# Gate projection as a stage of its own with seven products per 2 by 2 block, Fourier output pieces inside the attention steps

## What was changed

The gate projection leaves the attention steps. It becomes a stage before the queries' projection, in which each of 8 column tiles takes seven products of 128x512 with an inner size of 512 (12 matmuls each, 56 products) in place of eight. Its weights are combined on VectorE (`ga_sum`) and split (`ga_part`); four combinations of the activations (`Th`, `Tl`) are formed beside the Fourier stage; outputs are copied or added (`gate_copy`, `gate_sum`) and stored.

The Fourier result is kept as plain float32 (`Yr`), stored to DRAM (`y_d`, 2 MB), loaded again after the last values' projection (`Yb`) and split there. Its output projection is done in 32 half pieces of 6 matmuls, one behind each attention step. Both halves' queries, keys and values are projected first, and all 32 attention steps run in one loop: scores of step i, transposes of head 0 of step i-1, values of step i-2, transposes of head 1 of step i-1, half a Fourier piece. The transposed probabilities are double buffered, and ScalarE copies all of head 0's, VectorE the larger part of head 1's.

```diff
+        y_d = nc.dram_tensor("y_scratch", [P, 4, T], F, kind="Internal").ap()
...
-        fob = [sa("fo0", 14), sa("fo1", 15)]
-        ya = at("ya", [P, 4, T], F, SA + 8 * 4096)
+        fob = [at(f"fo{i}", [P, 512], F, H_(3) + 2048 * i) for i in range(2)]
+        ya = at("ya", [P, 4, T], F, H_(8))
...
+        Th = {x: at(f"Th{x}", [P, 4, 512], R, o) for x, o in ((5, S_(2)), (6, S_(6)), (7, R1A + 24576), (4, S_(10)))}
+        Tl = {x: at(f"Tl{x}", [P, 4, 512], R, o) for x, o in ((5, S_(0)), (6, S_(4)), (7, R1A + 16384), (4, S_(8)))}
+        Tr = {x: at(f"Tr{x}", [P, 4, 512], F, o) for x, o in ((5, S_(10)), (6, S_(4)), (7, R1A + 16384), (4, S_(8)))}
+        Tlow = at("Tlow", [P, 4, 512], F, R1A + 24576)
+        gst = [[at(f"gst{b}{n}", [P, 512], F, S_(12 + 2 * b) + 2048 * n) for n in range(4)] for b in range(2)]
+        gwb, gvb = [at(f"gwb{b}", [P, 512], F, R1A + 2048 * b) for b in range(2)], at("gvb", [P, 512], F, R1A + 4096)
...
+        G0 = len(WT)
         for half in range(2):
             for c0 in (512, 1024, 1536):
                 WT += [cols256(w_in2, c0 + 256 * half, 0), cols256(w_in2, c0 + 256 * half, 512)]
-            WT += [cols128(w_gate, 1024 * half + 128 * m) for m in range(8)]
+        WT += [cols256(w_fo, 128 * m, 0) for m in range(0, 8, 2)]
         WT += [cols256(w_ao, 128 * m, 0) for m in range(0, 8, 2)]
         WT += [cols128(w_o2, 128 * m) for m in range(8)]
...
+        SEQG = [(x, 0) for x in (1, 5, 6, 2, 7)]
+        for q in range(1, 8):
+            SEQG += [(1, q), (5, q), (4, q - 1), (6, q), (3, q - 1), (2, q), (7, q)]
+        SEQG += [(4, 7), (3, 7)]
+        NG = len(SEQG)
+        GSTEP = {x: s for s, x in enumerate(SEQG)}
+        GOUT = {2: (0, 0, 0), 7: (1, 1, 1), 4: (2, 1, 0), 3: (3, 0, 1)}
...
+            def gate_product(s):
+
+                x, q = SEQG[s]
+                if x == 1:
+                    PS["gpair", q] = q % 2, filled[q % 2]
+                    filled[q % 2] += 1
+                    if q < 2:
+                        empty(*PS["gpair", q])
+                    else:
+                        pe.wait_ge(S("gate_copy").at(GSTEP[4, q - 2]))
+                elif x == 5 and q >= 2:
+                    pe.wait_ge(S("gc_sum").at(4 * (q - 2) + 3))
+                elif x == 2:
+                    PS["gother", q] = 2, filled[2]
+                    filled[2] += 1
+                    if q < 2:
+                        empty(*PS["gother", q])
+                    else:
+                        pe.wait_ge(S("gc_sum").at(4 * (q - 2)))
+                elif x in (6, 7, 4):
+                    pe.wait_ge(S("gate_copy").at(GSTEP[{6: 1, 7: 6, 4: 7}[x], q]))
+                elif x == 3:
+                    pe.wait_ge(S("gc_sum").at(4 * q + 1))
+                b, occ = PS["gother" if x == 2 else "gpair", q]
+                c = HALF[q % 2] if x == 2 else HALF[int(x in (3, 5))]
+                o, first = psum[b][:, c], x in (1, 2, 5)
+                key = occ, (1, 5, 6, 7, 4, 3).index(x) if x != 2 else 0
+                PS["gproduct", s] = b, key
+                h, l = (t[gring(s)][:].rearrange("p (k m) -> p k m", k=4) for t in (Ah, Al))
+                of = gate_block(x) if x < 4 else [(Th[x][:, k, :], Tl[x][:, k, :]) for k in range(4)]
+                pe.wait_ge(S("a_part_hi").at((1, s)), S("a_part_lo").at((1, s)))
+                if x > 3:
+                    pe.wait_ge(S("t_hi").at((5, 6, 7, 4).index(x)), S("t_lo").at((5, 6, 7, 4).index(x)))
+                for k, (bh, bl) in enumerate(of):
+                    e.matmul(o, h[:, k, :], bh, start=first and k == 0, stop=False, skip_group_check=not first)
+                    e.matmul(o, l[:, k, :], bh, start=False, stop=False, skip_group_check=not first)
+                    i = e.matmul(o, h[:, k, :], bl, start=False, stop=k == 3, skip_group_check=not first)
+                i.then_inc(*S("ps_full", b).tick(key))
+
+            for s in range(NG):
+                gate_product(s)
+            rings["all"][1] = 2
+
...
+            def fo_piece(p):
+
+                i, late = divmod(p, 2)
+                m, hf = divmod(i, 2)
+                if i % 4 == 0 and not late:
+                    fo_w[0] = weight(("w_fo", m), 4)
+                n, wh, wl = fo_w[0]
+                t, c, ms = psum[3][:, 512:1024], HALF[hf], slice(128 * (m % 2), 128 * (m % 2) + 128)
+                if not late:
+                    if i:
+                        pe.wait_ge(S("fo_free").at(i - 1))
+                    else:
+                        empty(3, filled[3])
+                    pe.wait_ge(S("w_hi").at(n), lo_of(n))
+                for k in ((2, 3) if late else (0, 1)):
+                    pe.wait_ge(S("fy_hi").at(k), S("fy_lo").at(k))
+                    e.matmul(t, wh[:, k, ms], Yh[:, k, c], start=k == 0, stop=False)
+                    e.matmul(t, wl[:, k, ms], Yh[:, k, c], start=False, stop=False)
+                    x = e.matmul(t, wh[:, k, ms], Yl[:, k, c], start=False, stop=k == 3)
+                if late:
+                    x.then_inc(*S("fo_full").tick(i))
+                    GL[n] = i
 
             for half in range(2):
                 nm = lambda x: (half, x)
...
-                for i in range(NP):
-                    qk(half, i)
-                    for g in gate_steps(half, i) or [None]:
-                        steps_ = iter(()) if g is None else gate(half, g)
-                        next(steps_, None)
-                        if i:
-                            tr(half, i - 1, 0)
-                        next(steps_, None)
-                        if i:
-                            tr(half, i - 1, 1)
-                        next(steps_, None)
-                        if i:
-                            pv(half, i - 1)
+            for i in range(NP):
+                qk(i)
+                if i:
+                    tr(i - 1, 0)
+                if i > 1:
+                    pv(i - 2)
+                if i:
+                    tr(i - 1, 1)
+                    fo_piece(i - 1)
+            fo_piece(NP - 1)
             rings["all"][1] = 3
 
...
+            sp.wait_ge(S("pair_late").at((1, 0)))
+            gate_quarter(1, 1)
+            sp.wait_ge(*(out_at(("chan", par, j)) for par, j in CHAN))
+            e.dma_start(y_d, Yr[:]).then_inc(*S("y_out").tick(0, 16))
+            for s in range(NG):
+                gate_step(*SEQG[s])
+                if s >= 3:
+                    gate_out(s - 3)
+            feed(G0 + 2)
+            for s in range(NG - 3, NG):
+                gate_out(s)
...
+            def fo_out(i):
+                sp.wait_ge(S("fo_free").at(i))
+                e.dma_start(fo_d[i // 2][:, HALF[i % 2]], fob[i % 2][:]).then_inc(*S("fo_out", i % 2).tick(i, 16))
 
...
+            sp.wait_ge(full_at(((1, "v"), 1)), S("y_out").at(0))
+            e.dma_start(Yb[:], y_d).then_inc(*S("y_in").tick(0, 16))
...
+            def t_hi(x):
+                n = (5, 6, 7, 4).index(x)
+                act.wait_ge(S("t_pool").at((0, 3)) if x == 5 else S("t_raw").at((n, 1)))
+                e.activation(Th[x][:], Tr[x][:], ACT.Copy).then_inc(*S("t_hi").tick(n))
...
+            def gate_copy(s):
+
+                x, q = SEQG[s]
+                if x not in (1, 6, 7, 4):
+                    return
+                act.wait_ge(gproduct_full(s), S("y_out").at(0))
+                if x == 4:
...
+            chan_out(0, 1)
+            t_hi(7)
+            chan_out(1, 1)
+            for n in range(NG + 1):
+                if n:
+                    gate_copy(n - 1)
+                if n + 3 < NG:
+                    ga_part(n + 3)
+                if n == 4:
+                    t_hi(4)
...
+            def turned(i, x):
+
+                act.wait_ge(full_at(("tr", i, x), 1))
+                if i > 1:
+                    act.wait_ge(S("o_full").at(i - 2))
                 else:
-                    act.wait_ge(S("fo_out", 0).at(6), S("fo_out", 1).at(7))
-                o, ps = pt[x], psum[2]
-                o_ = e.activation(o[:, 512:768], ps[:, 512:768], ACT.Copy)
-                if window(i)[2]:
+                    act.wait_ge(S("heads").at((2, 1, 1)), full_at(((1, ("k", 1)), "T")), *gates_out())
+                o, ps = pt[i % 2][x], psum[2]
+                c0 = 512 if x else 0
+                o_ = e.activation(o[:, c0:768], ps[:, c0:768], ACT.Copy)
...
+            def fy_hi(k):
+                act.wait_ge(S("y_in").at(0), full_at(((1, "v"), 1)))
+                e.activation(Yh[:, k, :], Yb[:, k, :], ACT.Copy).then_inc(*S("fy_hi").tick(k))
 
...
+            for i in range(NP):
+                if i > 2:
+                    o_out(i - 3)
+                if i:
+                    turned(i - 1, 0)
+                soft(i, 0)
+                if i:
+                    turned(i - 1, 1)
+                soft(i, 1)
+                if i == 0:
+                    for k in range(4):
+                        fy_hi(k)
+                elif i % 2 == 0:
```

(117 more changed lines are left out.)

497 lines of the change are left out of this document (262 added, 235 removed).

## What the kernel has to compute

```python
hx = modulate(rms_norm(x, norm1_g[l]), sh1, sc1)
fx, qx, kx, vx = split_projection(hx @ w_in[l])
qx = axial_rope(rms_norm(qx, q_norm_g[l]))
kx = axial_rope(rms_norm(kx, k_norm_g[l]))
y_four = fourier_mix(fx)
y_attn = neighbourhood_attention(qx, kx, vx, kc, vc, rpb[l])
# gated_merge:
gates = jax.nn.sigmoid(h @ w_gate)
g_f, g_a = jnp.split(gates, N_BRANCHES, axis=-1)
merged = g_f * (y_four @ w_fo) + g_a * (y_attn @ w_ao)
return merged @ w_o
```

## Where the time went without the edit

| | |
|---|---|
| median of 3 runs | 2571.37 us (2571.21 to 2572.49) |
| span of the profiled execution | 2569.7 us |
| TensorE busy | 2551.7 us (99%) |
| VectorE busy | 1753.3 us (68%) |
| ScalarE busy | 1186.7 us (46%) |
| one low part of a weight tile (L2163), mean | 1240 ns |
| VectorE's copy of transposes from PSUM, 128x512 (L2795), mean | 688 ns |
| mean granted clock of TensorE | 1.000 |

### Profiler output for the unedited kernel

How to read it: one execution, slowest core, us unless ns; L and a number is a source line. 1 busy time by engine, 2 the same in 40 slices (tenths; PEclk the granted TensorE clock), 3 DMA queues, 4 the chain that set the end, 5 groups by cost and what they waited for, 6 DMA issues and landing times.

```text
span 2569.7 us, 41859 instructions
## 1 busy us (share of the span) xinstructions
PE 2551.7 (99%) x16868; PEld 2146.6 (84%) x16868; DVE 1753.3 (68%) x2491; ACT 1186.7 (46%) x1870; POOL 208.6 (8%) x248
## 2 busy tenths in 40 slices
PE   8999999999999999999999999999999999999999
PEld 7888888887888888888989778977887888888887
DVE  7555554569999979798625664666667777778563
ACT  6454445545444443457332443344545555554331
POOL 2232222300000001022000000000000000000000
PEclk9999999999999999999999999999999999999999
DMA  4212211236777799962433221121642444497763
GB/s 160 75 51 77 66 42 35 91 111 199 239 256 250 276 372 321 342 245 85 150 106 99 72 74 51 54 74 54 237 153 93 157 148 156 148 349 257 250 221 135
DMA packets 290913, 406.66 MB, mean 158 GB/s; under 512 B 15776, under 2 KB 162720, under 8 KB 290720
## 3 DMA queue, kind: packets, MB, share of 16 engines
q1 hardware_dynamic: 276464, 352.07, 40.2%
q0 software_dynamic: 14256, 51.91, 6.0%
HBM read 314.79 MB, written 89.13 MB: 157 GB/s over the span
## 4 chain that ended last, share of the span: by engine, by line
PE 79%; DVE 2%; ACT 1%; issue 0%; DMA 0%; DVEq 0%; ACTq 0%; SPq 0%
PE ps L1006 22%; PE ps L939 7%; PE ps L937 7%; PE ps L941 7%; PE ps L609 3%; PE ps L593 3%; PE ps L596 3%; PE ps L1193 3%; PE ps L719 2%; PE ps L723 2%; PE ps L721 2%; PE ps L1194 2%; PE ps L1198 2%; PE ps L1168 1%; PE ps L1021 1%; PE ps L1147 1%
## 5 line engine op out<-in xcount | busy, mean ns | idle before, releaser
L937 PE MATMUL ps<-Bh,Ah 128*128 128x512 f32 x896 | 349.6, 390 | 1.4 <-ACT vb L1764 1.4
L939 PE MATMUL ps<-Bh,Al 128*128 128x512 f32 x896 | 348.8, 389 | 1.5 <-DVE Al L2400 1.5
L2163 DVE TENSOR_TENSOR Wlo<-Wraw,Whi 128x1024 fp32r<-128x1024 f32 x100 | 122.4, 1240 | 206.8 <-ACT Whi L1566 206.3
L941 PE MATMUL ps<-Bl,Ah 128*128 128x512 f32 x640 | 249.0, 389 | 0.0
L1786 ACT ACTIVATE ftr_h<-ftr_r 128x1024 fp32r<-128x1024 f32 x112 | 118.8, 1060 | 241.5 <-DMA ftr_r<-b_scratch 241.5
L719 PE MATMUL ps<-Whi,Hh 128*128 128x256 f32 x736 | 212.2, 288 | 0.0
L1006 PE MATMUL ps<-ftr_h,wgt_h 128*128 128x512 f32 x848 | 210.1, 390 | 0.0
L1006 PE MATMUL ps<-ftr_l,wgt_h 128*128 128x512 f32 x848 | 209.4, 389 | 0.0
L1006 PE MATMUL ps<-ftr_h,wgt_l 128*128 128x512 f32 x848 | 209.4, 389 | 0.0
L723 PE MATMUL ps<-Whi,Hl 128*128 128x256 f32 x736 | 208.2, 283 | 0.0
L721 PE MATMUL ps<-Wlo,Hh 128*128 128x256 f32 x736 | 208.2, 283 | 0.0
(11 more groups left out here) (390 smaller groups left out, 5471.7 us busy)
## 6 DMA issues: line engine op xcount, KB each, us to landing
b_scratch<-qb SPq DMA_DIRECT2D x224, 256.0 KB, 3.0
wgt_r<-in_m_w SPq DMA_DIRECT2D x112, 512.0 KB, 4.5
ftr_r<-b_scratch SPq DMA_DIRECT2D x112, 512.0 KB, 6.0
pair<-in_m_w SPq DMA_DIRECT2D x128, 256.0 KB, 3.3
Wraw<-in_w_in SPq DMA_DIRECT2D x56, 512.0 KB, 4.1
mraw<-in_w_ada POOLq DMA_DIRECT2D x48, 512.0 KB, 4.4
mraw<-in_m_w1T POOLq DMA_DIRECT2D x32, 512.0 KB, 6.4
other<-in_m_w SPq DMA_DIRECT2D x32, 512.0 KB, 5.3
```

The lines of the kernel that those rows point to most:

```text
L937: e.matmul(o, h[:, k, :], Bh[x][:, k, :], start=first and k == 0, stop=False, skip_group_check=not first)
L939: e.matmul(o, l[:, k, :], Bh[x][:, k, :], start=False, stop=False, skip_group_check=not first)
L941: i = e.matmul(o, h[:, k, :], Bl[x][:, k, :], start=False, stop=k == 3, skip_group_check=not first)
L2163: e.tensor_tensor(Wlo[n % 4][:], Wraw[n % 2][:], Whi[n % 4][:].bitcast(F), ALU.subtract).then_inc(*S("w_lo", "v").tick(n))
```

## A guess before measuring

TensorE was taken to bound the kernel where the change acts, at full granted clock. From 2571 us, 32 less work plus holes of 6, 5 and 12 gave 2562 us, range 2547 to 2582.

## Timing with the edit

The edit cost 1.2% of the run time.

The changed kernel took 2602.66 us (median of 4, 2601.18 to 2604.08) beside 2571.9 us for the kernel before: a ratio of 1.012, 95% interval [1.0106, 1.0134]. The profiled execution has a span of 2599.6 us.

The account below looks back on a forecast made before the run.

Parts of the forecast that it names:

- 23 us for holes: TensorE holes added by the change: 6 us in attention steps, 5 at the first gate copy, 12 at the first attention step.
- The saving in products: TensorE: gate pieces of 188 us become 151 us, 37 less; Fourier output rises from 43 to 48 us; net 32 us less.
- The steady steps: Attention steps without gate filler: 6 us of TensorE work each, plus 0.2 us allowed for waiting, 6 us in all.
- The strongest way to the other side: Scores-to-transposes chain limits each step at 7 us, not 6.2: adds 26 us, 2588 us; slower by over 0.2% had 0.20.
- The store of the Fourier result: Gate stage's start: the first gate copy waits for the 2 MB store, estimated at 8 us; a 5 us hole.
- The start of the attention: First attention step: load, splits and a normalization take 15 us against 4 us of TensorE work; 12 us with what follows.

## Afterwards

### Why the prediction was wrong

**Outcome.** 2562 us was forecast, faster by 9 us, in a range up to 2582; the kernel took 2602.66 us, slower by 31 us. The main cause: the change takes TensorE's filler out of the attention steps and puts new transfers and sums beside it, and TensorE then stands still in a few places for 36.5 us more (idle time 54.5 us after, 18.0 before), with the lower clock behind each, which costs about 14 us more. The forecast had allowed 23 us for holes and nothing for the clock. The largest single hole is the fetch of a weight tile that ScalarE waits for in three attention steps. With the fetch requested one step earlier and nothing else altered, the changed kernel took 2586.4 us, 16.2 us less.

**The saving in products: right in kind, too large.** The prediction took 32 us net from TensorE (37 off the gates, 5 back for the Fourier pieces). Measured: the fourth attention step took 9.99 us before (1443.43 to 1453.42 us) and 5.95 us after, a later one 10.70 and 6.66, each 4.04 us less without any wait. The new step holds a Fourier piece of 1.56 us, so a gate piece had cost 5.60 us, 179 us in all, against 153 us for the 672 products at the 0.227 us between their starts. That is 26 us, less 6.4 us for the Fourier pieces (50 us, 43.5 in a stream): about 20 us. The forecast read 5.9 us off a single step and 0.224 us off another stage; both errors point the same way. TensorE's busy time agrees: with the four repairs named under the balance below together, where the mean granted clock is 0.999, it is 18.7 us less than before.

**The steady steps: right.** It allowed 6.2 us a step with little waiting. Ordinary steps took 5.94 to 6.66 us, 6.3 us on average, and TensorE waited for nothing in them. The strongest way to the other side that it named, a softmax chain that limits each step to 7 us and costs 26 us, did not happen. The kernel became slower by another road.

**The weight fetch: missing.** No term of the sum stood for the weight tiles of the attention's stage. The diff shows that the Fourier output's weights are now fetched while the attention runs; the source of the changed kernel has SyncE store a Fourier piece first and then request a tile, and ScalarE's next work behind the copy of that piece is to split the tile. The time that such a tile of the gate weights took in the kernel before was there to be read:

```profile
Wraw<-in_w_gate SPq DMA_DIRECT2D x16, 512.0 KB, 4.1
```

One such round trip, three times: TensorE waited 12.5 us in all, and its steps were 12.1, 11.7 and 12.9 us where the one after each took 6.0. Requesting the tile a step earlier took this wait away and gave 16.2 us.

**The clock: missing.** The prediction priced a hole at its own length. The granted clock in the 5 us behind a 4.2 us hole was 0.66, and products of 512 columns behind the 9.1 us hole started 0.43 us apart, not 0.23: that is the 1.2 GHz level for the 2.4 GHz one. The Trainium skill, "TensorE: Matmul & The Clock Gate", Part 1, has these two levels and says that activity releases the lower one; this trace agrees. In the account: TensorE was busy for 30 us at the low level. The same products take a little over half of that at the full level (0.23 us for 0.43), so about 14 us went to slow clock. TensorE's busy time fits this: with about 20 us less work it fell by 6.6 us only. Requesting the weight tile earlier removed 7.4 us of idle time and 6.5 us of busy time. The size varies: with GpSimd's subtractions taken out of the normalization, the same three fetches came at other moments and more of the work behind them ran slowly, so that the profiled execution kept almost nothing of the 3.7 us won before; the median gained 3.0 us.

**The store of the Fourier result: right in kind, too small.** A 5 us hole was forecast for the gate stage's start. The store took 6.3 us, faster than the 8 us estimated, but it began late, at 1315.2 us, 9.5 us behind the first gate product's start, and the hole was 9.1 us. Letting the one copy that shares no memory with the store go ahead of it gave 7.4 us, with the hole at 3.1 us. The late start is in good part GpSimd's doing: its sum held a VectorE subtraction for which ScalarE, and behind ScalarE the store, had to wait. With that sum moved, on top of the four repairs named below, the store began 5.1 us behind the first product and the hole was 0.5 us.

**The start of the attention: right in size, the load less to blame than thought.** 12 us were forecast, from a load that had to be waited for and 15 us of load, splits and normalization in a row. The load took 8.1 us, as estimated, and from its request to the end of that normalization 14.8 us passed. TensorE stood 5.5 and 3.6 us and ran at a lower clock between and behind, and the step that had no filler lost about 13 us in all (19.0 us from the first to the third scores, about 6 us of work). But ScalarE waited only 0.6 us for the load. By the timeline the first hole is the first softmax, behind two weight splits; it stayed 5.5 us in every run, and no run tested its cause. The second is the splits of the Fourier result: with transfer and splits in halves that hole fell from 3.6 to 0.9 us, and since the other splits then delayed the next step, only 1.3 us came of it.

**GpSimd's sums: missing.** The prediction had no term for work on GpSimd. Its four subtractions during the normalization lengthened VectorE's eight normalizations of half a row from 5.39 to 9.53 us and opened a 4.4 us hole in a stage that the diff hardly touches; another sum held a VectorE subtraction for 5.08 us in place of 0.69, and with it the store. Without the four subtractions the eight took 5.38 us and the hole was 0.3 us.

**The balance.** 20 us less work, 36.5 us more idle time and 14 us of slow clock make 30.5 us, against 29.9 us between the profiled spans. With four repairs together (the weight tiles requested earlier, the one copy ahead of the store, GpSimd's subtractions out of the normalization, the Fourier load and its splits in parts) the kernel took 2574.8 us, and with GpSimd's last sum moved as well 2572.0 us, level with the kernel before (ratio 1.0 [0.9991, 1.001]). So the loss is explained by these holes. Both kernels leave out the low parts of one combination of the activations, so they do slightly less than the changed kernel, though not on TensorE. What remains then, 11 us of waits for the softmax (5.5 us of it at the first step) and some waits of 1 to 2 us elsewhere, about eats the saving; whether these can be closed was not tried.

### What to carry to other kernels

Work that fills TensorE's time beside a serial chain is worth more than its count of products says. When it is taken out, go through the chain's steps and ask of each rare event in them (a weight fetch, a load, a first step) which in-order queue stands behind it; an ordinary step tells nothing of these. Price each hole above its length, for the clock behind it: 36.5 us of new idle time came here with about 14 us of slow clock, and the early request for the weight tile removed 7.4 us of the one and 6.5 us of the other. And a request for a transfer belongs ahead of anything on its queue that waits for the engine that will need the data.

### What the runs showed of the hardware that was not expected

VectorE and GpSimd hold each other up. A VectorE subtraction of 512 columns with both inputs in SBUF, begun at 1304.88 us while GpSimd's sum ran from 1303.10 to 1309.41 us, ended at 1309.96, half a microsecond behind that sum; alone it takes 0.68 us. When the sum was moved it ran to 1308.43 us, and the VectorE instruction under it, 2.29 us alone, ended at 1310.57, 2.1 us behind. So, as far as GpSimd's spans can be trusted, the VectorE instruction waits for the whole of GpSimd's and then runs. The Trainium skill, "SBUF — State Buffer", section "SBUF: two separate sides", says this: the two engines share a port pair as an exclusive lock, which a VectorE operation with two SBUF inputs takes too, against a GpSimd operation that reads SBUF, and "the other fully blocks". These numbers agree.

Not every VectorE instruction is held, and size is not what decides. GpSimd had another sum from 1294.59 to 1299.22 us in the changed kernel. Under it VectorE ran these two:

```profile
1295.60 1.22 DVE L2884 TENSOR_TENSOR Z<-ps,Z 128x1024 fp32r<-128x1024 f32 x1 [1.65 <-ACT Z L2112]
1297.38 1.86 DVE L2891 CAST Z<-mid 128x4 fp32r<-128x4 f32 x1 [0.56 <-PE ps L1152]
```

The first has one of its inputs in PSUM and took the 1.22 us that it takes alone. The second copies 4 columns within SBUF, 0.16 us in the kernel before, and ended with the sum, at 1299.24 us.

GpSimd pays as well: the same size of sum, 128x2048 with two inputs, took 4.63 us where no such VectorE instruction was under way when it began and 6.31 us where one was (1302.67 to 1304.96 us). The difference is about what was left of that VectorE instruction.
